# Hybrid attention layer: stick breaking right behind the first projections, a reordered gate phase, MLP rows turned by DMA

## The diff under test

- The memory rows' norm, turning, keys and values (memory(0)) and the turning of group 1's rows are woven into group 0's units; they get tiles of their own (`w1m`, `hm`, `hx`, `xm`, `xx`).
- The rotary angles of two groups share one tile of 128 partitions: 4 passes of 6 operations in place of 8 of 8.
- The last group's latent units use other tiles, so that the gate phase's first two row loads and its weights are issued during these units. The first group's first merge is done on VectorE.
- In the last group of the gate phase, two of GpSimd's residual additions come behind all merges, the first MLP unit is normed and turned earlier, and 5 up-slices in place of 3 stand between the last out-projection blocks.
- MLP rows are turned by a DMA transpose issued from SyncE, straight into `h2T`; VectorE then multiplies `h2T` by the gains in place. TensorE's transposes of that phase are gone.

```diff
@@ -461,13 +507,17 @@
                 yield from rows(("mv", b), tb)
 
         def side(n):
+            if n == 0:
+                yield from memory(0)
             if n >= 0:
                 yield from lowrank(n)
+            if n == 0:
+                yield from turn(("x", 1), 4, 2, None)
             if n + 1 < NQ:
                 yield from project(n + 1)
-                if (n + 1) % NG == 0:
+                if (n + 1) % NG == 0 and n >= 0:
                     yield from memory((n + 1) // NG)
-            if n + 2 < NQ:
+            if 0 <= n < NQ - 2:
                 yield from turn(("x", n + 2), 4, 2, place(n) + 10)
             if n == NQ - 1:
                 yield ("mm", 0)
...
         def memory(b):
-            yield from turn(("m", b), 2, 4, 5)
...
@@ -572,9 +622,9 @@
                 by_step[i] = complete
                 continue
             if i < after_sb[n]:
-                quota = -(-((WHOLE if n + 1 < NQ else 233) - LATER[n % NG]) * live(n, i + 1) // live(n, after_sb[n]))
+                quota = -(-((WHOLE if n + 1 < NQ else 233) + 54 * (n == 0) - LATER[n % NG]) * live(n, i + 1) // live(n, after_sb[n]))
             else:
-                quota = WHOLE - LATER[n % NG] + (12 if LATER[n % NG] else 4) * (i - after_sb[n] + 1)
+                quota = WHOLE + 54 * (n == 0) - LATER[n % NG] + (12 if LATER[n % NG] else 4) * (i - after_sb[n] + 1)
...
@@ -873,9 +934,11 @@
 
         def prepare(n2, at, n):
             if n2 == 0:
+                for _ in itertools.islice(ropes, 6):
+                    pass
                 scaled(("x", n2), 4, n)
-            yield ("at", at + 9)
-            if n2:
+            if n2 > 1:
+                yield ("at", at + 9)
                 scaled(("x", n2), 4, n)
             for kp in range(4):
                 yield ("fill", pj.at[("tr", "x", n2, kp)][1], 0)
@@ -883,13 +946,17 @@
                 turned(("x", n2), kp, 4, 2, C_GPRE)
 
         def side(n):
+            if n == 0:
+                yield from memory(0, -1)
             if n >= 0:
                 yield from lowrank(n)
+            if n == 0:
+                yield from prepare(1, 0, -1)
             if n + 1 < NQ:
                 yield from project(n + 1)
-                if (n + 1) % NG == 0:
+                if (n + 1) % NG == 0 and n >= 0:
                     yield from memory((n + 1) // NG, n)
-            if n + 2 < NQ:
+            if 0 <= n < NQ - 2:
                 yield from prepare(n + 2, place(n), n)
             if n == NQ - 1:
                 for j in range(24):
...
+        def prepare_second():
+            for tb, fill in enumerate((("mk", 0, 3), ("mv", 0, 0), ("mv", 0, 1), ("uk", 0, 0))):
+                yield ("fill", pj.at[fill][1])
+                stats(("x", 1), [tb])
+            yield ("fill", pj.at[("uk", 0, 2)][1])
+            roots(("x", 1), 4)
 
         def side(n):
+            if n == 0:
+                yield from prepare_second()
             if n + 1 < NQ:
                 yield from project(n + 1)
-                if (n + 1) % NG == 0:
+                if n < 0:
+                    stats(("m", 0), [0, 1])
+                    roots(("m", 0), 2)
+                elif (n + 1) % NG == 0:
                     yield from prepare(("m", (n + 1) // NG), 0, n)
-            if n + 2 < NQ:
+            if 0 <= n < NQ - 2:
                 yield from prepare(("x", n + 2), place(n), n)
 
...
-        def rope(n):
-
-            r = 8 * n
-            a, k, p = angs[n][:], kfs[n % 2][:], posis[n % 2][:]
-            e.wait_ge(s_posis[n % 2], 16 * (n // 2 + 1))
-            e.tensor_copy(out=a, in_=p).then_inc(s_rope, 1)
+        def rope(q):
+
+            r = 6 * q
+            a, k, p = angs[q][:], kfs[:], posis[q % 2][:]
+            e.wait_ge(s_posis[q % 2], 32 * (q // 2 + 1))
...
@@ -993,13 +1063,11 @@
             e.wait_ge(s_xs[tb], 16)
         load_chunks(order[2:NW])
         load_rows("w1v", None)
-        g1, g3, g6 = WORDER[("uk", 0, 3)], WORDER[("uk", 2, 3)], WORDER[("uk", 5, 3)]
+        g1, g3, g6 = WORDER[("uk", 0, 3)], WORDER[("uk", 2, 3)], WORDER[("uk", 6, 3)]
         a = WORDER[("mk", 1, 0)]
-        load_chunks(order[NW:g1])
-        load_rows("wmv", ("v", 0, 3))
-        load_chunks(order[g1:g1 + 4])
-        load_rows("w1v", ("mv", 0, 1))
-        load_chunks(order[g1 + 4:g3])
+        load_chunks(order[NW:g1 - 6])
+        load_memory_rows()
+        load_chunks(order[g1 - 6:g3])
         for i in range(16):
...
             slot, _, value = pj.at[("uq", n - 1, 7)]
             e.wait_ge(pj.free[slot], value)
-            e.wait_ge(s_sst, 16 * (NQ - 1))
+            e.wait_ge(s_sst, 16 * NQ // 2)
             for i, rows in enumerate((slice(64, 128), slice(0, 64))):
-                e.dma_start(out=cs[i][rows, :], in_=d["CS"][n][rows, :]).then_inc(s_csl, 16)
+                e.dma_start(out=cs[i][rows, :], in_=d["CS"][n]).then_inc(s_csl, 16)
 
         def store_rows(n):
             slot, _, value = pj.at[("tr", "x", n, 3)]
@@ -1067,17 +1141,26 @@
         for n in range(-1, NQ):
             if 0 <= n < NQ - 1:
                 load_sines(n + 1)
+            if n == 0:
+                store_rows(1)
             mem = n + 1 < NQ and (n + 1) % NG == 0
             early = [("m", (n + 1) // NG)] if mem else [("x", n + 2)] if n + 2 < NQ else []
             for key in early:
                 for tb in range(2):
                     load_tile(key, tb)
             if n < 0:
-                for m in range(2, NQ):
-                    load_pos(m)
-                for m in range(1, NQ):
-                    e.wait_ge(s_sines, m)
-                    e.dma_start(out=d["CS"][m], in_=angs[m][:]).then_inc(s_sst, 16)
+                for q in (2, 3):
+                    load_pos(q)
+                e.wait_ge(pj.full, pj.at[("pj", 0, 8)][1])
+                for tb in range(4):
+                    load_tile(("x", 1), tb)
+                for q in range(NQ // 2):
+                    e.wait_ge(s_sines, q + 1)
...
@@ -1101,6 +1184,7 @@
                     e.wait_ge(s_ost["mem"][i], 64 * NQ // 2)
                 e.wait_ge(s_oml, 16 * (NQ - 1))
                 gates.load(e, 0)
...
         e.wait_ge(s_ls, ad0[NU])
 
+    def stick_dead(e):
+
+        e.wait_ge(s_av, first[(NQ - 1, "mla")])
+        e.wait_ge(s_om, nm0[first[(NQ - 1, "mla")]])
+        e.wait_ge(s_ost["sb"][(NQ - 1) % 2], 64 * NQ // 2)
+
+    def computed(e):
+
+        e.wait_ge(s_av, NU)
+        e.wait_ge(s_om, nm0[NU])
+
     def early_gates(e):
 
...
@@ -1303,7 +1401,12 @@
                         e.wait_ge(gb.free[gslot], gafter)
                     g_ = gt[eb % 2][br]
                     e.tensor_tensor(out=g_[:], in0=ps[:, slot, :], in1=g_[:], op=ALU.mult).then_inc(gb.free[slot], 1)
+                    if n == 0 and br == 1:
+                        e.wait_ge(gb.free[slot], gb.at[("b", 0, eb, 1)][2])
+                        e.tensor_tensor(out=gt[eb % 2][0][:], in0=gt[eb % 2][0][:], in1=g_[:], op=ALU.add).then_inc(s_m0, 1)
...
                         y_norm(n - 1, 3)
-                    if n == NQ - 1 and br == 2 and eb == 6:
+                    if n == NQ - 1 and br == 2 and eb == 2:
                         mlp.scaled(e, 0)
-        mlp.turned(e, 0)
+                    if n == NQ - 1 and br == 2 and eb == 5:
+                        mlp.turned(e, 0)
+        mlp.square(e, 0)
         for tb in range(4):
+            mlp.square(e, tb + 1)
             y_copy(NQ - 1, tb)
-            if tb:
-                mlp.square(e, tb - 1)
         phase.last_norm = lambda tb: y_norm(NQ - 1, tb)
 
     def gpsimd(e, mlp):
         attention.weights_dead(e)
         for eb in range(8):
             if eb == 4:
...
-                e.dma_start(out=wout[:], in_=d["wout"], max_dma_last_dim=4096).then_inc(s_wout, 16)
-                attention.finished(e)
+                attention.stick_dead(e)
             e.dma_start(out=wb[eb][:], in_=d["wb"][eb].rearrange("i p k m -> p i k m"),
                         max_dma_last_dim=4096).then_inc(s_wb[eb], 16)
+        attention.sums_dead(e)
+        e.dma_start(out=wout[:], in_=d["wout"], max_dma_last_dim=4096).then_inc(s_wout, 16)
+        attention.computed(e)
 
         def residual(n, tb):
             e.wait_ge(s_rx[tb % 2], 16 * (2 * n + tb // 2 + 1))
@@ -1341,9 +1446,10 @@
                 mlp.load_weights(e, -1)
             for eb in range(8):
                 gts = gt[eb % 2]
-                slot, _, after = gb.at[("b", n, eb, 1)]
-                e.wait_ge(gb.free[slot], after)
-                e.tensor_tensor(out=gts[0][:], in0=gts[0][:], in1=gts[1][:], op=ALU.add).then_inc(s_m0, 1)
+                if n:
+                    slot, _, after = gb.at[("b", n, eb, 1)]
+                    e.wait_ge(gb.free[slot], after)
+                    e.tensor_tensor(out=gts[0][:], in0=gts[0][:], in1=gts[1][:], op=ALU.add).then_inc(s_m0, 1)
                 slot, _, after = gb.at[("b", n, eb, 2)]
                 e.wait_ge(gb.free[slot], after)
```

(158 more changed lines are left out.)

118 lines of the change are left out of this document (63 added, 55 removed).

## What the kernel has to compute

```python
h = rms_norm(x, ln_mix_pre)                      # x: (16, 2048, 1024)
c_q, c_kv, k_r, sb_qkv, q_m, gate_logits = split(h @ w_in)
# A: latent attention, causal softmax, 8 heads (64 without + 32 with rotary angles), low-rank q (384) and kv (256)
o_mla = causal_softmax_attention(q_full, k_full, v_mla)
# B: stick breaking, 8 heads of 64, strictly causal
log_a = log_sigmoid(z) + reverse_exclusive_cumsum(log_sigmoid(-z));  o_sb = exp(log_a) @ v
# M: 4 heads of 128 into 256 memory tokens, whose rows are normed and projected to keys and values
o_mem = memory_cross_attention(q_m, rms_norm(mem, mem_norm) @ w_mem_kv)
merged = sum(sigmoid(gate_i + b_i) * (o_i @ w_branch_out[i]) for i in 3 branches)
x = x + rms_norm(merged @ w_out, ln_mix_post)
h = rms_norm(x, ln_mlp_pre)
x = x + rms_norm(square(relu(h @ w_mlp_up)) @ w_mlp_down, ln_mlp_post)   # 1024 -> 4096 -> 1024
```

## Baseline

| | |
|---|---|
| three executions | 3429.02, 3236.8, 3128.34 us |
| the profiled execution, its own time | 3142.33 us |
| its span, slowest core (all cores 3103.3 to 3140.8) | 3140.8 us |
| granted TensorE clock of the cores | 0.965 to 0.973 |
| TensorE matmul busy | 2846.0 us (91%) |
| ScalarE busy | 1732.2 us (55%) |
| VectorE busy | 1256.6 us (40%) |
| GpSimd busy | 509.8 us (16%) |
| chain that ended last | PE 77%, ACT 6%, issue 5%, DVE 5%, DMA 5% |

### Profiler output for the unedited kernel

How to read it: one execution, slowest core, us unless ns; L and a number is a source line. 1 busy time by engine, 2 the same in 40 slices (tenths; PEclk the granted TensorE clock), 3 DMA queues, 4 the chain that set the end, 5 groups by cost and what they waited for, 6 DMA issues and landing times.

```text
span 3140.8 us, 49067 instructions; the slowest of 8 cores (3103.3 to 3140.8 us)
## 1 busy us (share of the span) xinstructions
PE 2846.0 (91%) x15856; PEld 1404.6 (45%) x15856; DVE 1256.6 (40%) x2222; ACT 1732.2 (55%) x2634; POOL 509.8 (16%) x488
## 2 busy tenths in 40 slices
PE   5688889799887989989989999999999999999997
PEld 2333333333333333333334444444566666666665
DVE  6545444343345445333323333334333343333432
ACT  2357789999865778989973333333232332333322
POOL 1110011000010101000014444444210010110101
PEclk9899999999998989989999999999999999999999
DMA  8753456142434844213346222225501010010100
GB/s 151 142 103 78 91 80 95 48 81 35 95 71 94 120 92 71 58 21 47 63 102 143 89 93 94 91 95 190 188 28 55 28 55 28 28 55 28 44 25 28
DMA packets 113776, 245.12 MB, mean 78 GB/s; under 512 B 8960, under 2 KB 44928, under 8 KB 111488
## 3 DMA queue, kind: packets, MB, share of 16 engines
q0 software_dynamic: 58560, 107.20, 21.4%
q1 hardware_dynamic: 54976, 134.79, 12.8%
HBM read 276.00 MB, written 73.14 MB: 111 GB/s over the span
## 4 chain that ended last, share of the span: by engine, by line
PE 77%; ACT 6%; issue 5%; DVE 5%; DMA 5%; SPq 0%; POOL 0%; DVEq 0%; POOLq 0%; ACTq 0%
PE ps L1519 14%; PE ps L1551 14%; PE ps L1225 9%; PE ps L370 7%; PE ps L1229 4%; PE ps L550 4%; PE ps L546 4%; PE ps L1210 4%; PE ps L533 3%; PE ps L504 3%; PE ps L497 3%; PE ps L524 2%; DMA t_ef<-x 2%; ACT t_aT L681 2%; PE ps L397 2%
## 5 line engine op out<-in xcount | busy, mean ns | idle before, releaser
L1519 PE MATMUL ps<-t_h2T,t_wup 128*128 128x256 bf16 x4096 | 523.0, 273 | 0.5 <-ACT t_rl L1572 0.5
L1572 ACT ACTIVATE t_rl<-ps 128x256 bf16<-128x256 f32 x512 | 194.8, 384 | 589.8 <-PE ps L1519 572.3
L1551 PE MATMUL ps<-t_wdn,t_uT 128*128 128x512 bf16 x2048 | 517.1, 379 | 0.0
L1519 PEld LDWEIGHTS ps<-t_h2T,t_wup 128*128 128x128 bf16 x4096 | 399.4, 98 | 138.8 <-issue 0.7
L1635 DVE TENSOR_TENSOR t_uT<-t_rl 128x256 bf16<-128x256 bf16 x512 | 213.6, 424 | 571.0 <-ACT t_rl L1572 550.2
L370 PE MATMUL ps<-t_hT,t_wch 128*128 128x512 bf16 (+1 forms) x1408 | 355.1, 386 | 35.1 <-DMA t_wch<-w 9.4
L701 ACT ACTIVATE t_ef<-ps 128x1024 f32<-128x1024 f32 (+2 forms) x320 | 288.7, 902 | 147.3 <-PE ps L497 146.3
L683 ACT ACTIVATE t_aT<-ps 128x1024 bf16<-128x1024 f32 (+1 forms) x352 | 301.1, 908 | 40.3 <-PE ps L504 21.7
L1225 PE MATMUL ps<-t_hTc,t_wg 128*128 128x512 bf16 x1344 | 317.5, 379 | 1.1 <-DMA t_wg<-wg 1.1
L1266 ACT ACTIVATE t_gt<-ps,t_cols 128x512 f32<-128x512 f32 x168 | 115.3, 688 | 361.8 <-PE ps L1225 360.2
L681 ACT ACTIVATE t_aT<-ps 128x1024 bf16<-128x1024 f32 (+2 forms) x320 | 289.1, 904 | 32.4 <-PE ps L550 31.5
(11 more groups left out here) (140 smaller groups left out, 3011.8 us busy)
## 6 DMA issues: line engine op xcount, KB each, us to landing
t_wch<-w POOLq DMA_DIRECT2D x144, 256.0 KB, 4.7
t_rx<-x SPq DMA_DIRECT2D x32, 512.0 KB, 6.9
out<-t_rx SPq DMA_DIRECT2D x32, 512.0 KB, 3.2
t_x<-out SPq DMA_DIRECT2D x16, 1024.0 KB, 5.0
out<-t_x SPq DMA_DIRECT2D x16, 1024.0 KB, 4.1
t_og<-oscr SPq DMA_DIRECT2D x8, 1536.0 KB, 10.3
t_wch<-wlow POOLq DMA_DIRECT2D x40, 256.0 KB, 6.0
t_xs<-x SPq DMA_DIRECT2D x16, 512.0 KB, 9.1
```

The costliest lines, as they stand in the source:

```text
L1519: m = e.matmul(ps[:, slot, 0:UT], wup[f // 4][:, k, (f % 4) * 128:(f % 4 + 1) * 128], h2T[n % 2][:, k, :], start=k == 0, stop=k == 7)
L1551: m = e.matmul(ps[:, 4 + z, :], uT[j % NU_T][:, tb * 128:(tb + 1) * 128], wdn[f // 4][:, f % 4, half * 512:(half + 1) * 512], start=f == 0 ...
```

## Expected

TensorE was taken to bound the kernel nearly everywhere, leaving its idle time at phase seams and MLP transposes to win: 20 + 8 + 14 + 17 = 59 us off 3140, so 3081 us, range 3035 to 3130.

## Timing with the edit

Faster: a run takes 1.3% less time than it did.

The kernel after takes 3091.8 us as the median of seven executions, the kernel before 3135.4 us; the ratio is 0.9872, with a 95% interval of 0.985 to 0.9895, so 1.3% less. The profiled executions have a span of 3091.0 us after and 3140.8 us before, so the profile of before is one of its slower executions.

What follows compares the result with a forecast made beforehand.

Steps and rivals of the forecast that it cites:

- four terms: Gains in us summed to 59: 20 at the start, 8 at the gate phase's begin, 14 at its end, 17 for MLP transposes.
- the gate phase's begin: Where the gate phase starts: one 8.8 us wait for a gate product should go; with earlier loads and weights, 8 us.
- The start: First stretch through group 0: about 20 of TensorE's 66 idle us (43 without the first rows) counted as won.
- woven into group 0 the memory work fills gaps: In group 0: moved memory work fills TensorE's gaps, though much side work is there; about 20 idle us won.
- Halving the angle work: At the start: half the angle work leaves VectorE, busier there than TensorE; no separate size, within the 20 us.
- The gate phase's end: There TensorE idles 13.4 of 40 us, clock loss about 6 more; the 9.1 us last-merge wait goes; 14 us counted.
- The transposes in the MLP: In the MLP: 224 transposes busy 17.1 us, all 256 about 18; nearly all comes back if DMAs land in time; 17 us.
- the strongest way to the slower side: MLP: DMA transposes overrun their window, stopping TensorE 8 us in 15 units, 120 us: 3200 us; over 2% slower 0.09.
- the window of 10: In each MLP unit: six slices, about 10 us, within which the DMA transposes must land.

## Looking back

### Why the prediction held in its total, and where its terms did not

The forecast was 3081 us, 59 us less than the 3140 us of the profiled execution before; measured were 3091.8 us, and the profiled executions differ by 35.9 us in the mean of the cores up to the last matmul. The direction held, and so did the range of 3035 to 3130 us, which is wider than the whole forecast gain. Of its four terms none was within a quarter of its size: three were too large by 28.5 us together, one too small by 5.5, so a part of the agreement is luck.

- The main cause of the gain, forecast at 8 us: **the gate phase's begin gave 13.5 us**, from 43.5 to 30.0 us between the last latent scores and the first out-projection block. The matmuls in it are the same 140; TensorE's idle time fell from 11.0 to 0.1 us and its time at 1.2 GHz, half of the full clock, from 9.4 us to none. The forecast saw the wait of 8.8 us for the first gate product, put it down to late loads and weights, and counted nothing for the clock. What held the product was VectorE's own queue: ahead of it VectorE waited for the last stores (3.0 us) and then for a broadcast of gains (6.0 us) that is needed only a group later. The change moves the wait for the broadcast to its first use and drops the one for the stores, in lines that the diff above does not print. With these two waits alone put back the stretch took 39.0 us, 9.0 us of it at half clock. With only the late branch weights put back it took 36.2 us, with both 40.0 us. The last 3.5 us fit GpSimd's shorter turn of 2.63 us a block in place of 3.45, which no run isolated.
- The start, forecast at 20 us of won idle time: group 1's sticks began 3.5 us earlier, and the end of the attention phase 8.5 us. The first sticks did start 26.4 us earlier, and group 0 paid 22.4 us back. With the memory's work put back ahead of the sticks, and all else as after, the sticks started 21.3 us later and group 1 only 1.3 us. The step that failed is "woven into group 0 the memory work fills gaps": its matmuls moved, they did not go away, and TensorE's idle time up to group 1's sticks hardly changed, from 72.9 to 71.9 us in the mean of the cores. It fell by 9.7 us ahead of the first sticks and rose by 8.7 us behind them. Halving the angle work did not help as forecast either: between 28 and 98 us VectorE's busy time on core 3 fell from 53.6 to 29.3 us, but TensorE's waits mostly changed their name. In the mean of the cores those for VectorE fell from 17.4 to 5.9 us, and those for the weight chunks rose from 3.9 to 16.3 us. With 0.75 MB of position broadcasts left out the sticks came 3.2 us earlier still; VectorE's wait for them, 5.2 us in the mean of the cores, went with them, so it is open which of the two counted. The other 5.0 us of the attention phase fall mostly into group 1 (1.6 us) and group 4, the first of the second sequence (3.4 us), and no run took them apart.
- The gate phase's end, forecast at 14 us: 7.3 us. The forecast read the slowest core alone. There TensorE waited 9.1 us for the last merge and idled 14.2 us between the last branch matmul and the first down matmul; on the other seven cores it waited 3.5 to 4.2 us and idled 8.7 to 9.5 us. In the mean of the cores the wait fell from 4.6 to 3.0 us, all idle time from 9.7 to 5.8 us, and the time at half clock from 9.8 to 1.3 us. The wait did not go: a residual addition of 2.4 us and the merge's own two additions on GpSimd still end behind the last branch matmul. No run undid this part of the change, so its share among the edits there is not shown.
- The transposes in the MLP, forecast at 17 us: 6.7 us net. Two things were off. The price was read from the busy time, 17.1 us for 224 (for all 256 that would be 19.5 us, not the 18 of the forecast), which is 1.2 us a unit; but a whole unit with its 16 lasts only 0.9 us longer (56.5 against 55.6 us). So all units but one gave 0.9 us each, some 13 us. And the first unit gave 6.5 us back.
- That loss is the one named as the strongest way to the slower side, "VectorE stands in its queue at the gains", at 8 us a unit. It came once and not 15 times. The transposes land 6.2 us after their issue in the median on core 3 and 9.6 us at most on any core, inside the window of 10 that the forecast gave them; but the first pair of the MLP's own stood on SyncE behind the gate phase's last row stores, 12 us after its rows were ready. VectorE stood 10.5 us on core 3, TensorE 4.0 to 5.5 us on the six cores with whole records, and half clock followed for 6.3 us in their mean. With the pair issued ahead of the last two stores the first unit took 55.6 us in place of 63.0, and the slowest core 3082.6 us in place of 3091.0. The Trainium skill, "DMA: Bandwidth & Descriptors", section "DMA Transpose (X-bar)", says that a plain DMA transpose can be issued from SyncE or ScalarE alone. All 32 transposes of this trace are indeed SyncE's. By that rule the way round is the order in such a queue, not a move to GpSimd's.

### What to carry to other kernels

A start that is made earlier by moving work behind it is worth only the idle time that the work had where it was, less what it finds where it goes: read the mark one stage further on before counting it. Read a wait on all cores before pricing it, as the slowest core may be slowest because of that very wait. At a seam, follow the chain past the wait that ends last, and ask of each semaphore in it whether the instruction behind it uses what is waited for: here a broadcast that was needed a group later held the whole entry. And when a transfer takes over an engine's work, look at what stands ahead of its issue in the queue, most of all at a phase's border, where two phases' programs follow each other on one engine.

### What the runs showed of the hardware

- The clock makes a short stop dearer than it is. Behind waits of 4.0 to 5.5 us on the six cores with whole records TensorE's clock was granted at 1.2 and not 2.4 GHz for 3.4 to 6.8 us (6.3 us in the mean), and the unit got 7.4 us longer than its 55.6; at the gate phase's begin, with VectorE's two waits put back, idle time of 6.8 us in the mean of the cores went with 9.0 us at 1.2 GHz, and with 0.1 us idle the clock did not fall.
- 16 transposes of 128x128 in a full stream of matmuls cost 0.9 us a unit, 0.056 us each, though their mean duration in the profile is 0.219 us.
- A DMA transpose of 128 rows of 1024 bf16 from SBUF to SBUF landed 3.1 to 7.6 us after its issue on core 3 (up to 9.6 us on another core), two in flight, beside stores and loads of other data, and left no trace in the other 14 units' lengths.
